# A trunk layer on eight cores: the first block of x moves to another DMA queue, and the first scale piece goes to the front

### What is the reference?

```python
def rmsnorm(x, g):
    xf = x.astype(jnp.float32)
    y = xf * lax.rsqrt(jnp.mean(xf * xf, axis=-1, keepdims=True) + EPS)
    return (y * g.astype(jnp.float32)).astype(x.dtype)

def modulation(cond, w_mod, b_mod):
    m = jax.nn.silu(cond) @ w_mod + b_mod
    return m.reshape(cond.shape[0], N_SUB, 3, D_MODEL)

def trunk_layer(x, mod, ...):
    sh, sc, gt = smg(0)
    u = rmsnorm(x, ln_pre[0]) * (1.0 + sc) + sh
    x = x + 0.5 * gt * rmsnorm(swiglu(u, f1u, f1d), ln_post[0])

    sh, sc, gt = smg(1)
    u = rmsnorm(x, ln_pre[1]) * (1.0 + sc) + sh
    mix_out, k, v = mixer(u, w_in, conv_w, lam_qk, subln_g, w_o, lambda_init, ctx_k, ctx_v)
    x = x + gt * rmsnorm(mix_out, ln_post[1])

    sh, sc, gt = smg(2)
    u = rmsnorm(x, ln_pre[2]) * (1.0 + sc) + sh
    x = x + 0.5 * gt * rmsnorm(swiglu(u, f2u, f2d), ln_post[2])
    return x, k, v
```

### What does the change do?

SyncE issues the two halves of block 0 of x, after cst and ahead of lam. GpSimd begins with the load of wmod 2, then sets its constants and issues the other pieces as before. TensorE does the products of wmod 2 ahead of the eight norm sums.

```diff
+        def load_x(e, b, g):
+            lo, hi = BLK[b]
+            e.dma_start(out=xT[:, 4 * g:4 * g + 4, lo:hi],
+                        in_=xT_d[4 * g:4 * g + 4, :, lo:hi].rearrange("c p t -> p c t")).then_inc(d_x[b][g], 16)
+
         def sp_prog(e):
             e.dma_start(out=cst[:], in_=cst_d).then_inc(d_cst, 16)
+            load_x(e, 0, 0)
+            load_x(e, 0, 1)
             e.dma_start(out=lamS.rearrange("p a b -> p (a b)"), in_=lam_d).then_inc(d_lam, 16)
             e.wait_ge(d_ring[0], 32)
...
-            load_x(0, 0)
-            load_x(0, 1)
+            load(*PIECES[0])
             e.memset(ones[:], 1.0).then_inc(PO.sem, PO("ones"))
             e.memset(epso, 128.0 * EPS).then_inc(PO.sem, PO("epso"))
             e.memset(epsc, 1024.0 * EPS).then_inc(PO.sem, PO("eps"))
-            for n in range(5):
+            for n in range(1, 5):
                 load(*PIECES[n])
-            load_x(1, 0)
-            load_x(1, 1)
-            load_x(2, 0)
-            load_x(2, 1)
+            load_x(e, 1, 0)
+            load_x(e, 1, 1)
+            load_x(e, 2, 0)
+            load_x(e, 2, 1)
...
             e.wait_ge(PO.sem, PO["ones"])
+            mod(0, 2, 3)
             pre(0, 0, 0, 8)
-            mod(0, 2, 3)
             up_first()
```

### Where does the old version spend its time?

The page is one execution under the profiler, slowest core; times in us unless marked ns, Lnnn a source line. Parts: engine busy times, 40 slices in busy tenths (PEclk is TensorE's granted clock), DMA queues, the critical chain, the costliest instruction groups (busy, mean ns, idle before and its releaser), DMA issues.

```text
span 925.2 us, 16310 instructions; the slowest of 8 cores (915.9 to 925.2 us)
## 1 busy us (share of the span) xinstructions
PE 861.1 (93%) x5772; PEld 477.0 (52%) x5862; DVE 379.3 (41%) x683; ACT 419.0 (45%) x730; POOL 40.6 (4%) x77
## 2 busy tenths in 40 slices
PE   2799999999999989999999997989999999999995
PEld 0347555555444654455555555454565555544455
DVE  0256522222115457726756563476622222211247
ACT  4043422222225657776898995677621111112332
POOL 3000000000000020000000000000000000000000
PEclk9999999999999999999999997999999999999998
DMA  8986877875701098246020209231075603530013
GB/s 183 186 196 100 153 122 130 136 118 99 127 0 46 1 160 172 80 93 136 1 47 2 47 9 168 55 65 28 1 137 97 131 2 69 110 73 1 23 69 138
DMA packets 19855, 81.17 MB, mean 88 GB/s; under 512 B 4160, under 2 KB 6592, under 8 KB 12992
## 3 DMA queue, kind: packets, MB, share of 16 engines
q0 software_dynamic: 12512, 68.23, 41.6%
q1 hardware_dynamic: 6864, 11.50, 3.4%
q10 hardware_dynamic: 400, 0.39, 0.1%
HBM read 132.60 MB, written 10.49 MB: 155 GB/s over the span
## 4 chain that ended last, share of the span: by engine, by line
PE 80%; DMA 5%; ACT 5%; issue 4%; DVE 4%; POOL 0%; DVEq 0%; ACTq 0%; POOLq 0%
PE ps L606 23%; PE ps L509 20%; PE ps L489 9%; PE ps L479 9%; PE ps L785 5%; DMA ring<-up 4%; PE ps L754 3%; PE ps L679 3%; PE ps L769 3%; DMA ring<-wv 2%; PE ps L436 1%; ACT R L1126 1%; PE ps L700 1%; ACT R L889 1%; DVE SC L1249 1%
## 5 line engine op out<-in xcount | busy, mean ns | idle before, releaser
L606 PE MATMUL ps<-R,ring 128*128 128x512 bf16 (+1 forms) x1231 | 228.8, 343 | 0.9
L509 PE MATMUL ps<-R,ring 128*128 128x512 bf16 (+2 forms) x1034 | 195.2, 346 | 7.9 <-DMA ring<-up 5.2
L606 PEld LDWEIGHTS ps<-R,ring 128*128 128x128 bf16 x1248 | 121.9, 98 | 103.2
L509 PEld LDWEIGHTS ps<-R,ring 128*128 128x128 bf16 x1056 | 103.0, 98 | 94.1 <-issue 10.9
L479 PE MATMUL ps<-R,ring 128*128 128x512 bf16 (+1 forms) x515 | 105.4, 342 | 2.3 <-ACT R L889 0.5
L489 PE MATMUL ps<-R,ring 128*128 128x512 bf16 (+1 forms) x520 | 105.4, 343 | 0.4
L971 ACT ACTIVATE SC<-ps 128x512 bf16<-128x512 f32 (+1 forms) x72 | 37.7, 524 | 131.5 <-PE ps L606 123.6
L944 ACT ACTIVATE SC<-ps 128x512 f32<-128x512 f32 (+1 forms) x66 | 34.5, 524 | 126.5 <-PE ps L479 123.0
L1356 DVE TENSOR_TENSOR R<-ps,SC 128x512 bf16<-128x512 f32 (+1 forms) x66 | 39.6, 602 | 123.6 <-PE ps L489 120.9
L479 PEld LDWEIGHTS ps<-R,ring 128*128 128x128 bf16 x528 | 51.3, 97 | 46.1 <-issue 3.5
L1126 ACT ACTIVATE R<-ps,small 128x1024 bf16<-128x1024 f32 x64 | 69.2, 1112 | 10.9 <-PE ps L769 9.5
(11 more groups left out here) (140 smaller groups left out, 739.1 us busy)
## 6 DMA issues: line engine op xcount, KB each, us to landing
ring<-up POOLq DMA_DIRECT2D x22, 1024.0 KB, 13.4
ring<-wmod POOLq DMA_DIRECT2D x18, 1024.0 KB, 15.5
ring<-dn POOLq DMA_DIRECT2D x8, 1408.0 KB, 11.1
yT<-xTs SPq DMA_DIRECT2D x17, 256.0 KB, 2.1
xTs<-xT POOLq DMA_DIRECT2D x4, 1024.0 KB, 26.8
ring<-wc POOLq DMA_DIRECT2D x4, 768.0 KB, 17.2
vout<-R SPq DMA_DIRECT2D x10, 256.0 KB, 3.1
kT<-R SPq DMA_DIRECT2D x8, 256.0 KB, 3.3
```

The lines of the kernel that those rows point to most:

```text
L509: return e.matmul(bank(3 * half + q % 3, 258 if ext else NB[b]), lhsT=w[:, k, col:col + 128], rhs=uE[:, k, :] if ext else uB[b][:, k, :], ...
L606: mm = e.matmul(bank(g % 3, n), lhsT=w[:, k, col:col + 128], rhs=rhs[b][:, k, :], start=(k == 0), stop=(k == nk - 1))
```

### What were the times without the change?

| | before |
|---|---|
| time, median of 3 runs | 928.77 us (926.48 to 929.92) |
| the profiled execution's own time | 926.73 us |
| its span, slowest core (4) | 925.2 us; cores 915.9 to 925.2 us |
| TensorE matmul, busy | 861.1 us (93%) |
| ScalarE, busy | 419.0 us (45%) |
| VectorE, busy | 379.3 us (41%) |
| chain that ended last | TensorE 80%, DMA 5%, ScalarE 5%, issue 4%, VectorE 4% |

### What did the forecast say?

The prediction took the kernel to be bound by its loads, with the chain of waits ending at the second up piece's landing. Landings 1.5 us earlier gave 928.8 - 1.5 = 927.3 us, range 924.3 to 930.3.

### Faster or slower?

Change in run time: +2.5%.

The kernel after takes 950.62 us (median of 4 runs, 949.05 to 952.01) against 927.62 us before (926.37 to 929.92); the ratio is 1.0247, with a 95% interval of 1.023 to 1.0263. The prediction was 927.3 us with a range to 930.3.

What follows compares the result with a forecast made beforehand.

Steps and rivals of the forecast that it cites:

- No byte is removed and the opening is filled, so every piece lands earlier, by 1.5 us: Opening of the transfer stream: first scale piece issued 1.9 us earlier, later pieces at most 1.9 earlier, 1.5 us taken.
- Either x still lands first or the two streams share evenly, and then nothing waits: Start of kernel: x first, ScalarE's first scaled chunk some 0.7 us late, before old 26.09; even sharing, scale products earlier.
- The whole chain hangs on the landings of the pieces, so it moves as one: Waits from GpSimd's issues to the second up piece's landing: all shift together, that piece landing at about 37.5 us.
- The new order on TensorE costs little: Last four squares wait for sums behind the scale products (0.99 us); exponential ends near 24.5 us, when first up piece lands.
- The strongest way to slower: Start of kernel: x and scale piece both land near 20 us, first up products about 2 us later, 931 us.

### Why was the prediction wrong?

**The main cause.** After the change the first block of x stands on another queue than the weight pieces, and while both queues have work the transfer engines serve as many packets of the one as of the other, whatever a packet holds. So the second half of x landed at 43.19 us instead of 13.93, lam behind it at 45.54 instead of 4.29, and TensorE's first up products began 23.6 us later. Between 18 and 37 us the engines served 384 packets of the pieces and 379 of x, with 2.81 MB in the ones and 0.72 MB in the others. A half of x is 1 MB in 512 rows of 2 KB, a packet each; at 379 packets in 19 us these take 25.7 us, and the trace has 26.5 us from the first half's arrival to the second's (16.68 to 43.19 us). Before, x stood ahead of all pieces on one queue and was there at 13.93 us. The Trainium skill, "DMA: Bandwidth & Descriptors", section "Queues, rings and completion order", says that each engine goes round the queues that have work and switches at packet boundaries. The traces agree, with 384 to 379 here, 34 to 35 between 12 and 14 us, and 642 to 635 with smaller packets; the order of single packets is in no view. With each of the first five pieces loaded as four transfers, so that their packets are a quarter as large, the kernel took 931.48 us in place of 950.62. That makes the unequal packets the cause of all but some 2.5 us (0.27%), and not the second queue as such.

**No byte is removed and the opening is filled, so every piece lands earlier, by 1.5 us.** It held for the first pieces and then wore off. On core 0 the scale products, which there waited for the landing of their piece in both kernels, started at 17.37 us instead of 19.78. By the DMA view the second up piece, the one the forecast was hung on, took 35.9 us from its issue at 3.48 us on core 0, against 32.9 us from 5.04 before, so it landed at 39.4 us instead of 37.9. On core 3 it landed at 38.1 us instead of 38.3, and 37.5 was forecast. Between 10 and 20 us the slowest core moved 175 GB/s, where it was 200 before; why was not tested. And which bytes come first counts as well as how many come. One queue was an order (x, then pieces); two queues are a division, and it gave the pieces 84.6% of the engines.

**Either x still lands first or the two streams share evenly, and then nothing waits.** This step failed. For the sum I considered only these two divisions, and so put the delay of x at nothing; it was 29.3 us (43.19 - 13.93). Row for row the delay can be worked out: a piece is 1024 KB in rows of 8 KB as written, a half of x 1024 KB in rows of 2 KB, so a half of x lets through four pieces, and four pieces at 6.3 us are 25 us. But nothing measured before the change showed that the two queues are served row for row. Of the two divisions the even one was run: with the quartered pieces the two queues wrote 1.18 and 1.16 MB in the same 12 us. There x held up nothing, as forecast: the first up products began at 27.9 to 29.7 us over the eight cores, as with the new order alone (27.5 to 29.4). But the scale products, forecast to come earlier, came at 19.9 to 21.7 us, against 19.8 to 21.3 before.

**The whole chain hangs on the landings of the pieces, so it moves as one.** It held for the kernel before, where the up piece at 39.02 us was the last to come. The chain of waits names the last of several; it doesn't say how close the next one is. x was needed by ScalarE's squares, and ScalarE works in order: the first scaled chunk (x times scale), which needs only the first half of x, stands behind the squares of the second half and the norm. With x at 43.19 us, TensorE's first up products came at 49.65, 23.6 us late, and the kernel ended 23.0 us late.

**lam was left out of the sum.** lam, 128 KB of inputs for the mixer, stands behind x on SyncE's queue, and VectorE waits for it before anything else. It came at 45.54 us instead of 4.29. On the slowest core the squares, sums and norm (to 48.8 us) were still later than lam's consumers, so it cost nothing there; on core 0, where VectorE got lam at 45.60 us and the first up products followed at 48.01, it was the last to come. So it was on six of the eight cores (all but 3 and 4), where the chain of the first 60 us runs through lam. Moving x hurt twice, by x itself and by what stands behind it; what lam costs by itself wasn't run.

**"The new order on TensorE costs little."** Right in the total, short in the detail. With the order alone changed and x left on GpSimd's queue the kernel took 928.58 us, ratio 0.9984 (0.9968 to 1.0001), though its first up products began 2.5 us later than before. The forecast had the first scaled chunk some 0.7 us behind the first up piece, still ahead of the old start: from the start of the scale products (18.6) to there 6.6 us, and the trace has 7.8 (20.79 to 28.58). It left out the norm sums between the last squares and the table load, and the first scaled chunk itself takes 0.7 us. With the queue alone changed it took 949.97 us. The two together are the kernel after, 950.62 us.

**The strongest way to slower** had the right direction and half of the mechanism: x and the scale piece delaying one another, both landing near 20 us, 931 us. The scale piece was there by 17 us; x's second half came 23 us later than I had put it. The term that was mis-sized in it is the delay of x: some 6 us assumed, 29.3 measured. In the forecast of 927.3 us itself that term stood at nothing.

### What carries over to other kernels?

Before a transfer that something waits for is moved to a second queue, look at what will be in flight on the first one, and at the size of the packets on both: while both have work, the small-packet transfer gets one packet for each large one, here 16% of the engines. An urgent transfer is safe ahead of the others on their own queue, or on another queue if the others are held back (932 us here) or cut into packets of its size (931 us); both were still 0.3 to 0.4% slower than x ahead of the pieces on one queue. Whatever stands behind it on its queue, even 128 KB, inherits its delay.

### What did the runs show of the hardware that I had not expected?

- Packets are served one for one between the two queues to within 2%, at four times the size on one side as well as at equal sizes.
- GpSimd's transfers started later than SyncE's. The first piece was issued at 1.56 us and its queue moved nothing before 6 us on core 3, while SyncE's had the engines to itself (202 packets from 4 to 6 us, 97.1%). With x first on GpSimd's queue, issued at 1.58 us in the kernel before, that queue moved 6 packets from 2 to 4 us and 48 from 4 to 6 (core 4).
- The same x makes other packets on the other queue. Over the whole kernel its 2.1 MB left GpSimd's queue with 544 packets fewer (12512 to 11968) and SyncE's with 1056 more (6864 to 7920). With only x, cst and lam in flight on SyncE's queue, 3 to 13 us of the kernel that held its pieces back, the view has 1200 packets for 2.22 MB (1.85 KB each) at 222 GB/s; on GpSimd's queue before, 5 to 13.9 us, it has 558 for 2.31 MB (4.1 KB each) at 259 GB/s. So the early start on SyncE's queue was worth almost nothing even with the engines to itself: x was complete at 13.55 us against 13.93.

The DMA views these numbers come from, first the kernel with the pieces held (3 to 13 us, core 7), then the kernel before (5 to 13.9 us, core 4):

```profile
q1 hardware_dynamic: 1200, 2.22, 87.7%
```

```profile
q0 software_dynamic: 558, 2.31, 97.6%
```
